# Feature-major q, k and latent up-projections, handed to the heads through DRAM, in a two-sequence encoder layer

## The diff under test

- The host passes x twice, as it is and transposed (`x_t`), and the q and k columns of `w_in` as eight contiguous tiles of 128 features, ordered so that the first and the second rotary halves of four heads are separate tiles; `w_uq` and `w_ukv` are reordered alike.
- x is no longer transposed on PE. Half rows of `x_t` (128 features x 512 tokens) are scaled by the gain and split (`x_hi`, `x_lo`). The root mean square comes from a second load of x (`x_squares`); its reciprocal is spread over the partitions by eight small products (`spread`) and multiplied into the rotary tables, or applied when v and the latent rows are evicted.
- q and k: features are on the partitions of the result, the weight tile is stationary and 512 tokens stream. Rotated halves are split and written to DRAM (`write_qk`); a head is loaded from there ready for its scores (`load_head_a`). The rounds are gone.
- v is split once for all heads into `v2`, the latent columns are one unit of 416 columns.
- The up-projection works likewise: 14 groups of two 512-column products, rotated or evicted, split, the q and k rows written to DRAM in ten pairs of transfers (`write_b`) through three buffers, heads loaded by `load_head_b`. Its weights are split on POOL.
- The phases end without drains or barriers. The loops over sequences, heads and chunks are unrolled.
- Squares of the second sequence's x are taken within the first one's MLP, and its first x rows and weights are split before the last down-projection's additions.

```diff
-                    def round_(r, m, heads_staged):
...
-                        pe.wait_ge(s_mid, m + ONE)
-                        if r % 2 == 0:
-                            pe.wait_ge(s_st["q" if r < 2 else "k"], heads_staged * 32)
-                        (prep_q if r < 2 else prep_k)(r % 2)
...
-        def end(eng):
-            eng.drain().then_inc(s_phase, 1)
...
+            def load_head_b(s, h):
+                e, last = h % 2, 3 + 2 * (h // 2)
+                if h >= 2:
+                    sp.wait_ge(s_sc, 128 * s + 64 + 8 * (h - 2) + 8)
+                for m in range(3):
+                    sp.wait_ge(s_bwr[m], 32 * (B_WRITES[m] * s + len([i for i in range(last + 1) if i % 3 == m])))
+                for hl, qdst, kdst in ((0, qh, kh), (1, ql, kl)):
+                    sp.dma_start(qdst[e][0:HA, :], qnd[hl, h * HA:(h + 1) * HA, :]).then_inc(s_hd[e], 16)
+                    for o_ in range(2):
+                        sp.dma_start(qdst[e][HA + 16 * o_:HA + 16 * o_ + 16, :],
+                                     qrd[hl, o_, 16 * h:16 * h + 16, :]).then_inc(s_hd[e], 16)
+                    sp.dma_start(kdst[e][0:HA, :], knd[hl, h * HA:(h + 1) * HA, :]).then_inc(s_hd[e], 16)
+
+            def write_b(s, i):
+                sp.wait_ge(s_bl, 14 * s + i + 1)
+                for hl, src in ((0, b_hi[i % 3]), (1, b_lo[i % 3])):
...
+                for i in range(4):
+                    write_b(s, i)
+                sp.wait_ge(s_krl, s + 1)
+                for e in range(2):
+                    sp.dma_start(kh[e][HA:HB, :], krh[:].bitcast(F32)).then_inc(s_krw, 16)
+                    sp.dma_start(kl[e][HA:HB, :], krl[:].bitcast(F32)).then_inc(s_krw, 16)
+                load_head_b(s, 0)
+                load_head_b(s, 1)
+                for i in range(4, 10):
+                    write_b(s, i)
...
+                def qk_unit(U, h):
+                    r = 2 * U + h
+                    dst, tok = pair[r % 3], half(h)
+                    if r >= 3:
+                        pe.wait_ge(s_ms, 8 * s + r - 2)
+                    if U == 0:
+                        for k in range(NK):
+                            pe.wait_ge(s_alo, 16 * s + NK * h + k + 1)
...
+                    for o_ in range(2):
+                        if h == 0:
+                            pe.wait_ge(s_wl, 8 * s + 2 * U + o_ + 1)
+                        passes = []
+                        for k in range(NK):
+                            passes += three(w_hi[o_][:, k, :], w_lo[o_][:, k, :], at_hi[k][:, tok], at_lo[k][:, tok])
+                        product(dst[:, half(o_)], passes).then_inc(s_mq, 1)
...
+                qk_unit(0, 0)
+                qk_unit(0, 1)
...
+                spread(0)
+                qk_unit(1, 0)
+                spread(1)
+                qk_unit(1, 1)
...
+                    if i >= 5:
+                        pe.wait_ge(s_bl, 14 * s + i - 2)
...
+                    for t in range(NT):
+                        x_hi(0, NK + t)
+                        x_squares(0, t, junk)
+                    x_rms(0)
...
+                        act.wait_ge(s_bro if i < 2 else s_bm, 2 * s + i + 1 if i < 2 else 14 * s + i + 1)
+                        free(act, s_bwr[i % 3], 32 * (B_WRITES[i % 3] * s + i // 3))
+                        act.copy(b_hi[i % 3][:], src).then_inc(s_bh, 1)
...
+                    if i == 5:
+                        act.wait_ge(s_krt, s + 1)
+                        act.copy(krh[:], pair[3][0:ROT, :]).then_inc(s_krh, 1)
...
+                if s + 1 < N_SEQ:
+                    dve.wait_ge(s_xsd, s + 2)
+                    dve.reciprocal(xrs[:], xsd[:]).then_inc(s_xrs, 1)
+                    w_lo_split(s + 1, 0)
+                    x_lo(s + 1, 0)
+                    w_lo_split(s + 1, 1)
+                    for n in range(1, 4):
+                        x_lo(s + 1, n)
+                for t in range(NT):
+                    add_down(t, NCH - 1)
```

More of the change, by code:

```diff
@@ new lines, in _ @@
+                for t in range(NT):
+                    tok = slice(t * P, (t + 1) * P)
+                    if t == 0:
+                        pe.wait_ge(s_vwl, 4 * s + 4)
+                    if t < 4:
+                        pe.wait_ge(s_vlo, 16 * s + 13 + t)
+                    else:
+                        pe.wait_ge(s_eva, NT * s + t - 3)
+                    passes = []
+                    for k in range(NK):
+                        passes += [(at_hi[k][:, tok], wc_hi_k(k)), (at_hi[k][:, tok], wc_lo_k(k)), (at_lo[k][:, tok], wc_hi_k(k))]
+                    product(bank(t % 4)[:, 0:NC_IN], passes).then_inc(s_cm, 1)
@@ L590, in osum @@
                         mm.then_inc(s_mi, 1)
-                    def step(e, n, t, left):
-                        pe.wait_ge(s_pr, n * 8 + t + 1)
+                    scores(0)
+                    scores(1)
+                    if between:
+                        between()
+                    pe.wait_ge(s_pr, b + 1)
+                    scores(2)
+                    for G in range(STEPS):
+                        pe.wait_ge(s_pr, b + G + 1)
                         for hb in range(2):
-                            pe.wait_ge(s_ptlo, n * 16 + 2 * t + hb - 1 + LO_CREDIT)
+                            free(pe, s_ptlo, 2 * (b + G) + hb - 1)
@@ L774, in _ @@
                 for b in range(1, 4):
-                    up(b, 0, True)
-                def next_chunk(c, last):
-                    up(0, c, False)
+                    up(b, 0)
+                for c in range(1, NCH):
+                    up(0, c)
                     down(c - 1, False)
                     for b in range(1, 4):
-                        up(b, c, False, last)
-                with pe.Fori(1, NCH - 1) as c:
-                    next_chunk(c, False)
-                next_chunk(NCH - 1, True)
+                        up(b, c, c == NCH - 1)
                 down(NCH - 1, True)
-                end(pe)
         @block.scalar
@@ new lines, in attention, with exp, evict @@
+                def attention(mixer, scale, hooks):
+                    b, bg = (2 * s + mixer) * STEPS, (2 * s + mixer) * GROUPS
+                    def exp(G):
+                        h, t = G // NT, G % NT
+                        act.wait_ge(s_nm, b + G + 1)
+                        free(act, s_pt, 2 * (b + G) - 2)
+                        act.activation(prob[G % 2][:], pair[G % 2][:], ACT.Exp, bias=nm[:, G % 4:G % 4 + 1], scale=scale,
+                                       accum_out=den[:, h % 2, t:t + 1]).then_inc(s_pr, 1)
+                    def evict(g):
+                        act.wait_ge(s_pv, bg + g + 1)
+                        act.copy(ot[:], bank(6)[:, 0:2 * P]).then_inc(s_ot, 1)
+                    exp(0)
+                    for G in range(STEPS):
+                        if G + 1 < STEPS:
+                            exp(G + 1)
+                        if G % 2 == 0 and G >= 4:
+                            evict(G // 2 - 2)
```

1638 lines of the change are left out of this document (831 added, 807 removed).

## The program it belongs to

```
hn   = rmsnorm(x, g_attn);   proj = hn @ w_in            # 1024 x 1952: q 512, k 512, v 512, c_q 256, c_kv 128, k_rope 32
A:   8 heads x 64, rotary q and k; three dilated windows, merged by their softmax denominators
B:   qb = rmsnorm(c_q) @ w_uq  (8 x (64 + 32 rotary));  kv = rmsnorm(c_kv) @ w_ukv  (8 x (64 k + 64 v)); shared rotary k_rope
     dense softmax attention, 8 heads, key width 96
x    = x + concat(rmsnorm(o_a), rmsnorm(o_b)) @ w_o
u    = depthwise_conv3(rmsnorm(x) @ w_up) + b;           x = x + (silu(gate) * val) @ w_down      # d_ff 2816
y    = rmsnorm(x, g_final)
```

## Where the time went without the edit

| | us |
|---|---|
| median of three runs (lowest, highest) | 3114.06 (3111.93, 3116.53) |
| profiled execution, its span | 3114.5 |
| PE busy in the span | 3028.0 |
| VectorE busy | 1899.6 |
| ScalarE busy | 1258.5 |
| mean granted TensorE clock | 0.992 of 2.4 GHz |

### Profiler output for the unedited kernel

How to read it: one execution, slowest core, us unless ns; L and a number is a source line. 1 busy time by engine, 2 the same in 40 slices (tenths; PEclk the granted TensorE clock), 3 DMA queues, 4 the chain that set the end, 5 groups by cost and what they waited for, 6 DMA issues and landing times.

```text
span 3114.5 us, 49572 instructions
## 1 busy us (share of the span) xinstructions
PE 3028.0 (97%) x18064; PEld 2666.3 (86%) x18064; DVE 1899.6 (61%) x2950; ACT 1258.5 (40%) x2125; POOL 0.2 (0%) x4
## 2 busy tenths in 40 slices
PE   8999999999999999999999999999999999999998
PEld 7988988899888888888799899888998888888887
DVE  5549978885454554445555499788854544445455
ACT  5027756764322212222340277566643222222223
POOL 0000000000000000000000000000000000000000
PEclk9999999999999999999999999999999999999999
DMA  3212202103111111112231222011031111111122
GB/s 124 61 47 49 63 1 69 40 23 107 31 58 48 56 52 41 47 47 68 79 97 48 57 50 52 21 54 35 27 102 39 53 52 54 47 41 47 47 68 81
DMA packets 275607, 169.92 MB, mean 55 GB/s; under 512 B 143905, under 2 KB 260513, under 8 KB 275489
## 3 DMA queue, kind: packets, MB, share of 16 engines
q1 hardware_dynamic: 275488, 168.34, 18.4%
HBM read 124.27 MB, written 8.39 MB: 43 GB/s over the span
## 4 chain that ended last, share of the span: by engine, by line
PE 92%; issue 3%; ACT 2%; DVE 2%; DMA 1%; DVEq 0%; SPq 0%; ACTq 0%; PEldq 0%; PEld 0%
PE pair L473 73%; PE pair L600 7%; PE pair L576 4%; PE pair L578 4%; PE pair L588 2%; PE pair L648 2%; PE pair L478 1%; DMA stqb<-qb 0%; DVE x L1458 0%; DMA wst<-in_w_in 0%; ACT at_hi L803 0%; ACT junk L794 0%; DVE at_lo L1132 0%; DVEq L243 0%; ACT pr_a L889 0%
## 5 line engine op out<-in xcount | busy, mean ns | idle before, releaser
L473 PE MATMUL pair<-at_hi,wu_hi 128*128 128x512 f32 x1408 | 550.3, 391 | 5.7 <-DVE at_lo L1132 5.2
L473 PE MATMUL pair<-at_lo,wu_hi 128*128 128x512 f32 x1408 | 549.5, 390 | 0.0
L473 PE MATMUL pair<-at_hi,wu_lo 128*128 128x512 f32 x1408 | 549.3, 390 | 0.0
L473 PEld LDWEIGHTS pair<-at_hi,wu_hi 128*128 128x128 f32 x1408 | 265.1, 188 | 62.2 <-DVE at_lo L1132 5.7
L1458 DVE TENSOR_TENSOR x<-pair,x 128x1024 f32<-128x1024 f32 x176 | 215.1, 1223 | 166.9 <-PE pair L473 166.9
L473 PEld LDWEIGHTS pair<-at_hi,wu_lo 128*128 128x128 f32 x1408 | 265.1, 188 | 55.2
L473 PEld LDWEIGHTS pair<-at_lo,wu_hi 128*128 128x128 f32 x1408 | 265.1, 188 | 54.8
L473 PE MATMUL pair<-wd_hi,h_hi 128*128 128x512 f32 x704 | 274.8, 390 | 1.2 <-DVE x L1458 1.2
L473 PE MATMUL pair<-wd_hi,h_lo 128*128 128x512 f32 x704 | 274.2, 390 | 0.0
L473 PE MATMUL pair<-wd_lo,h_hi 128*128 128x512 f32 x704 | 274.2, 389 | 0.0
L1421 DVE SCALAR_TENSOR_TENSOR cv<-pair,cw,cv 128x1023 f32<-128x1023 f32 x42 | 53.9, 1284 | 312.7 <-ACT cv L1046 312.7
(11 more groups left out here) (192 smaller groups left out, 6805.6 us busy)
## 6 DMA issues: line engine op xcount, KB each, us to landing
ust<-in_w_up SPq DMA_DIRECT2D x88, 512.0 KB, 3.8
ust<-in_w_down SPq DMA_DIRECT2D x44, 512.0 KB, 4.1
wst<-in_w_in SPq DMA_DIRECT2D x15, 1024.0 KB, 5.5
xt<-in_x_seqs SPq DMA_DIRECT2D x18, 512.0 KB, 3.4
stqa<-qk SPq DMA_DIRECT2D x32, 256.0 KB, 3.5
stka<-qk SPq DMA_DIRECT2D x32, 256.0 KB, 3.6
x<-in_x_seqs SPq DMA_DIRECT2D x16, 512.0 KB, 6.5
wost<-in_w_o SPq DMA_DIRECT2D x8, 1024.0 KB, 5.3
```

Source lines behind the costliest of these rows:

```text
L473: mm = pe.matmul(dst, lhs, rhs, start=(i == 0), stop=(i == n - 1))
```

## Measured

Faster: a run takes 2.2% less time than it did.

The changed kernel takes 3046.0 us (median of four runs, 3040.94 to 3048.26), the kernel before 3112.99 in the same setting: a ratio of 0.9779, with a 95% interval of 0.9765 to 0.9793. The forecast was 3016, its range 2975 to 3068. The profiled span fell from 3114.5 to 3044.5, by 70.0 where 98 were forecast.

What follows compares the result with a forecast made beforehand. PE, busy 97%, was taken to bound the kernel, with DVE alongside in attention A. Terms -17 - 23 - 50 + 29 - 30 - 6 - 1 = -98 took 3114.5 to 3016 us, range 2975 to 3068.

Steps and rivals of the forecast that it cites:

- rival 3: Unrolled MLP: straight-line instruction fetch starves PE; at 0.243 us a matmul the gain is gone, at 0.25 3156 us; chance 0.04.
- Rival 4: Attention A: the heads' rounds were free since DVE bounds it anyway, no gain in its steps, 3050 us; chance 0.02.
- rival 2: Up-projection: the buffer wait does not bite as issues or writes are quicker, +5 instead of +14.5, 2997 us; chance 0.10.
- The up-projection: To B's first step: ACT's eighth cast waits for a write queued on SP, +14.5 us twice, bounds +5 and +23.
- a sign of being wrong: Listed as refuting the forecast: a granted clock below 1 through the up-projection or the loading.
- The joins: Joins of the output projection and the MLP: drains go, -3 us twice, bounds 0 to -4.
- The inputs: Input stages to the last latents: -17 us in the first sequence, -23 in the second.
- 173.3 - 21.8 - 0.5 = 151: Input stage: PE's content for one sequence, 173.3 us, leaves 151 us from the third q and k unit's start.
- The join's wait of 7 us: Join of the sequences: PE waits about 7 us for the first add_down behind DVE's splits for the next sequence.
- Attention: Steps without rounds in every head, plus shorter start and end in A: -25 us twice in A, -15 twice in B.
- DVE bounds A as much as PE: Attention A: the new step is DVE's as much as PE's, DVE's operations making about 2.95 us a step.
- rival 1: Up-projection and first loading: PE goes cold and runs at half clock, 8 us a sequence and 15, 3047 us; chance 0.14.

Runs made afterwards that it cites:

- E5: Changed kernel plus 80 useless 512-column matmuls on PE in the up-projection, filling its wait ahead of the eighth low part; 3044.1 us.
- E2: Changed kernel with ACT's statistics of the first output row put behind the eviction of the last but one output at attention B's end; 3037.3 us.
- E6: Changed kernel loading x_t first, then x into eight buffers, weight tiles 2, 3 and tables last; ACT takes half rows before squares; 3033.8 us.
- E3: Changed kernel with casts and subtractions of q and k weight tiles 4 and 5 moved ahead of the third rotated unit's cast; 3025.7 us.
- E10: Changed kernel with one extra 128 x 512 DVE subtraction per pair of steps in the last four heads of attention A; 3048.4 us.
- E4: Changed kernel with DVE's seven steps for the next sequence placed one by one behind the last down-projection's additions, at the sequences' join; 3033.2 us.
- E1: Changed kernel with all ten up-projection writes issued on SP ahead of the k-rope rows and heads 0 and 1; 3028.5 us.

## Review

### Why the prediction was right and where it was wrong

**Direction and mechanism** were right: the rounds' share of a step, read from the last head of the kernel before, went in every head, 5.94 and 6.87 us a pair to the second decimal. The MLP kept its pace, 0.2274 us a matmul, so rival 3 fell. The Trainium skill (Runtime: NRT & Kernel Launch, Instruction fetch mechanics) says that fetch is sequential and hidden; the trace agrees. Rival 4 fell with the steps, rival 2 with the buffer wait.

**The up-projection** (forecast +14.5, measured +26.3 and +26.6) had the right chain with wrong sizes, and two of the terms were those that the prediction called unseen. Counted from the first product: SP turned to the k-rope rows at 25.5 (24 forecast); 20 issues took 11.4 us, not 9, at 0.5 to 0.6 each where 0.42 was taken from one row; the write took 7.9 us until ACT could go on, not 3.5, as it came behind reads that the transfer engines were still busy with (the last of them landed 5.6 us after SP had reached the write), while the 2.4 us was a transfer without such company; the rest took 20.0 instead of 16.5, as ACT's next two casts waited for writes too (446.77, 449.21, 451.69) and the seven low parts came 1.75 us apart instead of 1.25. Together 65 instead of 53. Its bound of +23 was too narrow too. The prediction wrote "behind 3 MB of reads" and then didn't divide them by the 368 GB/s of its own row; that alone gives 8 us. The trace of the kernel before had both sizes in the group of rows 11, behind its median (issue: least, median, most in ns; then the landing):

```profile
L299 SPq DMA_DIRECT2D stqb<-qb x28: 615/616/744, 471.1 to 2186.4; - x28
...
DMA to landing us min/median/max: 2.4/2.4/7.8
```

The two issued at 471.1 and 471.9, with the engines at 0.67, took 7.1 and 7.4 us. PE's wait came before the eleventh group, not the tenth. The granted clock fell below 1 in the stage (0.83), which the prediction had called a sign of being wrong; by E5 it wasn't what cost.

**The joins** (forecast -6, measured +7.6) were taken as drains that vanish. The step that failed is that no order was compared there: on ACT the statistics of the first output row had moved ahead of an eviction, and E2, which has the order of the kernel before in this place, is back at 10.5 us.

**The inputs** (forecast -40, measured -24.3). The third unit came at 46.3, not 42, because the prediction priced the loading by bytes and not by the order in which two buffers let SP issue them (20.0 us of waits; E6). Behind it, "173.3 - 21.8 - 0.5 = 151" was right as PE's content: E3 measures 150.9. But the prediction checked only the third unit's weights for being late, not the fifth's, and 4 us of wait with its slow restart came in each sequence. The join's wait of 7 us was right (7.44).

**Attention** (forecast -80, measured -103.8) gained more than was thought for a reason in the reading, not in the chip: the transposes at 425.29 and 706.87, taken for the 64th step's, are the 63rd's; these are the last ones:

```profile
431.47 1.31 PE L600 MATMUL pair<-idn,pr_a 128*128 128x128 f32 x8
...
711.43 1.25 PE L600 MATMUL pair<-idn,pr_b 128*128 128x128 f32 x8
```

In A this only shifted 6 us between the steps and the tail: the 6 us that were to come from moving the weight casts to POOL were never in the tail, which is 5.6 us before and 5.1 after. In B it left 4.6 us a sequence out. The rest is that the last three steps have no scores to make and the first four come quicker, so 63 intervals are shorter than 63 mean ones. The statement that DVE bounds A as much as PE was wrong (E10), without effect on the sum.

The sum missed by 28: +24 from the up-projection, +16 from the inputs, +12 from the joins and what follows, and -24 from attention. The range held because errors of both signs met, which is luck. That rival 1's time was hit is chance too: E5 shows that its mechanism cost 0.7 us at most in the up-projection, and in the loading, its other place, the clock was at 0.95 of full (10 to 46.3 us) and PE waited for rows of x_t again behind the slow products. Three slips in the working change nothing: the second sequence's terms add up to 206.3, not 206.5; all bounds on the good side give 2973 and all on the bad side 3086, not 2980 and 3080; and 1.5 MB at 368 GB/s are 4 us, not 5.

### What to carry to other kernels

When a change routes data through one in-order transfer queue, write down for every buffer which transfer frees it and everything that is queued ahead of that transfer, and divide those bytes by the rate that the trace shows; then put what the next stage needs first ahead of what it needs later. A stage's sum of work is not enough at its edges: compare, engine by engine, the order of instructions and transfers at each join before and after, for five such places were worth more (72 us) than the change itself had gained (67 us). And a time that comes out as a rival said doesn't make the rival's cause true: take the suspected cost away and see whether the time moves.

### What the runs showed of the hardware that was not expected

A wait of the same length may or may not be followed by a low clock. At the end of attention B, PE waited 2.97 us in the changed kernel and then ran 256-column products 0.21 us apart (685.15 to 685.37 above; granted clock 0.54 from 684.80 to 695.06). In E4, which has the same instructions in this place, it waited 2.96 and went on at 0.12 (granted clock 1.00 from 685.12 to 692.50):

```profile
685.12 0.36 PE L582 MATMUL pair<-pt_hi,v 128*128 128x256 f32 x1 [2.96 <-ACT ot L892]
685.32 0.28 PE L583 MATMUL pair<-pt_lo,v 128*128 128x256 f32 x1
685.43 0.28 PE L582 MATMUL pair<-pt_hi,v 128*128 128x256 f32 x1
```

The stretch took 15.21 us in the one and 12.33 in the other. At the start of the MLP the fall comes late: behind a wait of 2.6 us the changed kernel runs four products at full pace, then some eight at half (granted clock 0.71 in the stretch below), then at full pace again; E2, with the same wait, has 1.00 and is 1.7 us faster in that stage. What decides it, no run here shows.

```profile
809.14:815.00 5.86, 5.86 (x19) 4.63 (x20) 2.22 (x2) 0.37 (x1) 0.00 (x0) 0.71 0.00 0
```

The transfer engines, fully busy, moved 400 to 420 GB/s while 128 partitions were written to DRAM, and only 207 to 286 while rows of 16 to 64 partitions were read back (E1, 440 to 456 us): a head's bytes took up to twice as long as a write's.
